# Adding the forgetting-attention bias in TensorE's accumulation instead of in VectorE's add

**Profiler page.** One profiled execution on the slowest core, in us unless ns is written; L12 is line 12 of the kernel. 1 busy time (PEld: TensorE's weight loads), 2 busy tenths in 40 slices (PEclk: granted clock), 3 DMA queues, 4 the chain that ended last, 5 costly groups with the idle time before them and its releaser, 6 DMA issues.

```text
span 1163.5 us, 14575 instructions
## 1 busy us (share of the span) xinstructions
PE 1152.0 (99%) x5424; PEld 946.3 (81%) x5424; DVE 706.5 (61%) x911; ACT 546.0 (47%) x626; POOL 51.2 (4%) x94
## 2 busy tenths in 40 slices
PE   7999999999999999999999999999999999999998
PEld 6888888878888888888888888888777888888887
DVE  5555554746787765555485556458798677555542
ACT  4444442655546454444354444346554664444440
POOL 2000000000000000000000000020241100000000
PEclk9999999999999999999999999999999999999999
DMA  9756475543444666555646555556533345655550
GB/s 287 250 185 201 181 260 193 201 145 109 154 154 144 200 188 193 184 192 217 189 146 193 183 204 186 198 160 237 197 110 121 104 140 180 212 183 182 180 181 37
DMA packets 143023, 208.29 MB, mean 179 GB/s; under 512 B 9336, under 2 KB 100616, under 8 KB 142976
## 3 DMA queue, kind: packets, MB, share of 16 engines
q1 hardware_dynamic: 139152, 197.75, 51.7%
q0 software_dynamic: 3248, 9.06, 2.3%
q10 hardware_dynamic: 576, 0.85, 0.2%
HBM read 206.56 MB, written 2.64 MB: 180 GB/s over the span
## 4 chain that ended last, share of the span: by engine, by line
PE 97%; DVE 1%; ACT 1%; DMA 1%; issue 0%; ACTq 0%; DVEq 0%
PE bank L1399 29%; PE bank L1401 29%; PE bank L1400 29%; PE bank L1507 2%; PE bank L1614 1%; PE bank L1613 1%; PE bank L1421 1%; PE bank L1626 1%; DMA const<-in_consts 1%; PE bank L1585 1%; PE bank L1654 1%; PE bank L1653 1%; PE bank L1652 0%; PE bank L1610 0%; DVE w_lo L969 0%
## 5 line engine op out<-in xcount | busy, mean ns | idle before, releaser
L969 DVE TENSOR_TENSOR w_lo<-raw,w_hi 128x2048 fp32r<-128x2048 f32 (+1 forms) x187 | 425.1, 2277 | 213.6 <-ACT w_hi L679 213.0
L1399 PE MATMUL bank<-w_hi,xT_hi 128*128 128x512 f32 (+1 forms) x1112 | 442.5, 398 | 1.5 <-DVE w_lo L969 1.5
L1401 PE MATMUL bank<-w_hi,xT_lo 128*128 128x512 f32 (+1 forms) x1112 | 432.4, 389 | 0.0
L1400 PE MATMUL bank<-w_lo,xT_hi 128*128 128x512 f32 (+1 forms) x1112 | 431.5, 388 | 0.0
L679 ACT ACTIVATE w_hi<-raw 128x2048 fp32r<-128x2048 f32 (+1 forms) x187 | 354.6, 1900 | 109.1 <-PE bank L1401 109.1
L1399 PEld LDWEIGHTS bank<-w_hi,xT_hi 128*128 128x128 f32 x1112 | 208.9, 188 | 51.0 <-issue 8.6
L1401 PEld LDWEIGHTS bank<-w_hi,xT_lo 128*128 128x128 f32 x1112 | 208.8, 188 | 44.4
L1400 PEld LDWEIGHTS bank<-w_lo,xT_hi 128*128 128x128 f32 x1112 | 209.2, 188 | 39.8
L1399 PE MATMUL bank<-w_hi,hT_hi 128*128 128x512 f32 x352 | 137.7, 391 | 0.0
L1401 PE MATMUL bank<-w_hi,hT_lo 128*128 128x512 f32 x352 | 137.0, 389 | 0.0
L1400 PE MATMUL bank<-w_lo,hT_hi 128*128 128x512 f32 x352 | 137.0, 389 | 0.0
(11 more groups left out here) (247 smaller groups left out, 731.0 us busy)
## 6 DMA issues: line engine op xcount, KB each, us to landing
raw<-in_ffn_w_gate SPq DMA_DIRECT2D x88, 512.0 KB, 4.0
raw<-in_ffn_w_up SPq DMA_DIRECT2D x88, 512.0 KB, 4.9
raw<-in_ffn_w_down SPq DMA_DIRECT2D x88, 512.0 KB, 4.1
raw<-in_w_in SPq DMA_DIRECT2D x76, 512.0 KB, 4.6
raw<-in_w_out SPq DMA_DIRECT2D x16, 512.0 KB, 4.6
raw<-in_w_branch_moba SPq DMA_DIRECT2D x4, 512.0 KB, 4.4
raw<-in_w_branch_sb SPq DMA_DIRECT2D x4, 512.0 KB, 4.4
raw<-in_w_branch_a SPq DMA_DIRECT2D x4, 512.0 KB, 4.2
```

The lines of the kernel that those rows point to most:

```text
L969: dve.tensor_tensor(w_lo[s][:, 0:n], raw[s][:, 0:n], w_hi[s][:, 0:n], ALU.subtract).then_inc(lo_done, 1)
L1399: pe.matmul(dst, st(hi), mhi, start=start, stop=False)
L1400: pe.matmul(dst, st(hi), mlo, start=False, stop=False)
L1401: return pe.matmul(dst, st(lo), mhi, start=False, stop=stop)
```

**Old kernel.**

- time before, median of 3 runs: 1165.41 us (1165.3 to 1166.85)
- time of the profiled execution: 1165.3 us
- its span in the trace: 1163.5 us
- PE busy: 1152.0 us (99%), 5424 instructions
- VectorE (DVE) busy: 706.5 us (61%)
- ScalarE (ACT) busy: 546.0 us (47%)
- GpSimd (POOL) busy: 51.2 us (4%)
- chain that ended last: PE 97%, DVE 1%, ACT 1%, DMA 1%

**Computes.**

```python
SEQ, D_MODEL, HEAD_DIM, N_HEADS_FOX = 256, 1024, 64, 8

def fox_attention(q, k, v, log_f):
    # logit[t,s] = q_t.k_s/sqrt(Dh) + sum_{s<j<=t} log f_j, causal
    cum = jnp.cumsum(log_f, axis=1).transpose(0, 2, 1)
    for start in range(0, S, Q_BLOCK):                     # Q_BLOCK = 128
        end = start + Q_BLOCK
        logits = einsum('bqhd,bkhd->bhqk', q[:, start:end], k[:, :end]) * HEAD_DIM ** -0.5
        logits = logits + cum[:, :, start:end, None] - cum[:, :, None, :end]
        logits = where(kpos <= qpos, logits, -1e30)
        p = softmax(logits)
        outs.append(einsum('bhqk,bkhd->bqhd', p, v[:, :end]))
```

**Change tried.** The negated cumulated gates are no longer sent through HBM. ScalarE writes their fp32r high part (`ncum_hi`), VectorE the rest (`ncum_lo`), and ScalarE also copies an 8x8 identity to `pick`. For each fox head TensorE adds the row of that head to the scores in PSUM: a column of `pick`, broadcast to 8x128, is the stationary operand and a row block of `ncum_hi` or `ncum_lo` the moving one. There are four such fp32r matmuls for each of eight heads (two of 128 columns, two of 256), placed behind the two fp32 score matmuls that they accumulate to. VectorE adds the causal mask in one operation, as for the other heads. The bank of the cumulated gates now counts as read by VectorE, in the slot behind its product. GpSimd's transfers and mask additions are gone, and with them ScalarE's wait before it writes gate rows over the tiles.

```diff
--- before.py
+++ after.py
@@ -131,7 +131,7 @@
         for slot, kind, what in items_of(b):
             it = Item()
             it.b, it.slot, it.kind, it.what, it.i, it.m = b, slot, kind, what, i, m
-            it.reader = "a" if kind in ("TR", "IX", "CU") else "d"
+            it.reader = "a" if kind in ("TR", "IX") else "d"
             reads[it.reader] += 1
             it.read = reads[it.reader]
             if kind == "IX":
@@ -235,16 +235,7 @@
         toep = mb("toep", [P, NH, SEQ])
         hg = mb("hg", [P, 4])
 
-        ncum = mb("ncum", [NH, SEQ])
-
-
-        def cum_bias(h):
-
-            return gate[:, h // 2 % 2, NB * (h // 4) + SEQ * (h % 2):NB * (h // 4) + SEQ * (h % 2 + 1)]
-
-        def cum_plain(h):
-
-            return y[1][:, h // 4, P * (h % 4):P * (h % 4 + 1)]
+        ncum_hi, ncum_lo, pick = (mb(n, [NH, w], F32R) for n, w in (("ncum_hi", SEQ), ("ncum_lo", SEQ), ("pick", NH)))
 
 
         at = [0]
@@ -333,9 +324,7 @@
         head_read = sem("head_read")
         indexed = sem("indexed")
         y_hi = sem("y_hi")
-        cum_out = sem("cum_out")
-        cum_in = sem("cum_in")
-        cum_masked = sem("cum_masked")
+        cum_hi = sem("cum_hi")
         tri_in = sem("tri_in")
         tri_done = sem("tri_done")
         gated = sem("gated")
@@ -370,7 +359,6 @@
 
         bias_row = nc.dram_tensor("bias_row", [NH, SC], F32).ap()
         bias_rows = nc.dram_tensor("bias_rows", [NH, P, SC], F32).ap()
-        cum_rows = nc.dram_tensor("cum_rows", [NH, SEQ], F32).ap()
 
 
         ffn_w = [("ffn1_w_gate", "ffn1_w_up", "ffn1_w_down"), ("ffn2_w_gate", "ffn2_w_up", "ffn2_w_down"),
@@ -622,25 +610,6 @@
                     pool.dma_start(bfor, a["b_forget_2"].partition_broadcast(P)).then_inc(mix_in, 16)
 
 
-            cu = [it for it in ITEMS[1] if it.kind == "CU"][0]
-            last_ix = [it for it in ITEMS[1] if it.kind == "IX"][-1]
-            pool.wait_ge(read_a, cu.read)
-            pool.dma_start(cum_rows, ncum[:]).then_inc(cum_out, 16)
-            pool.wait_ge(cum_out, 16)
-            pool.wait_ge(squared, 12)
-            for half in range(2):
-                pool.dma_start(gate[:, :, half * NB:(half + 1) * NB],
-                               cum_rows[4 * half:4 * half + 4, :].rearrange("(t h) s -> t (h s)", t=2)
-                               .partition_broadcast(P)).then_inc(cum_in, 16)
-            pool.wait_ge(cum_in, 32)
-            for h in range(NH):
-                pool.tensor_tensor(cum_bias(h).rearrange("p (k s) -> p k s", k=2),
-                                   cum_bias(h).rearrange("p (k s) -> p k s", k=2),
-                                   causal[:, 0:P].rearrange("p (o s) -> p o s", o=1).to_broadcast([P, 2, P]),
-                                   ALU.add).then_inc(cum_masked, 1)
-            pool.wait_ge(read_a, last_ix.read)
-            pool.dma_start(y[1][:].rearrange("p t (h s) -> p (t h) s", s=P),
-                           cum_rows[:, 0:P].partition_broadcast(P)).then_inc(cum_in, 16)
             pool.wait_ge(evac_act, 24)
             chain = [0]
 
@@ -810,9 +779,6 @@
                             mv(xg[:, tt, c0:c0 + HW], src[:], True)
 
                 def gate_rows(j):
-                    fox = [it for it in HEADS if it.what[0] == "fox"]
-                    if j < 8:
-                        act.wait_ge(read_d, fox[4 * (j - 6) + 3].read)
                     for tt in range(TT):
                         wait_chunk(act, ph, j, tt)
                         act.activation(gate[:, tt, (j - 6) * NB:(j - 5) * NB], bank[2 * (j % 2) + tt][:], ACT.Copy,
@@ -821,12 +787,15 @@
                 def turn(it):
 
                     name, tt = it.what if it.kind == "TR" else ("cu", 0)
+                    if name == "cu":
+                        act.activation(pick[:], const[0:NH, C_ID:C_ID + NH], ACT.Copy)
                     act.wait_ge(scored, it.i + 1)
                     S = bank[4 + it.i % 2]
                     t = slice(tt * P, (tt + 1) * P)
                     full = S[:].rearrange("p (k t) -> p k t", k=4)
                     if name == "cu":
-                        ins = act.activation(ncum[:], S[0:NH, 0:SEQ], ACT.Copy, scale=-1.0)
+                        act.activation(ncum_hi[:], S[0:NH, 0:SEQ], ACT.Copy, scale=-1.0).then_inc(cum_hi, 1)
+                        return
                     elif name == "kk":
                         act.activation(dkT[:, t], S[:, 0:P], ACT.Copy, scale=hg[:, 3:4])
                         ins = act.activation(ikT[:, t], S[:, P:2 * P], ACT.Copy)
@@ -1184,15 +1153,8 @@
                     kind, h = it.what
                     if kind == "dsa":
                         dve.wait_ge(bias_ready, h + 1)
-                    if kind == "fox":
-                        dve.wait_ge(cum_masked, h + 1)
-                        dve.wait_ge(cum_in, 48)
-                        ends = [z.rearrange("p (k s) -> p k s", s=P)[:, 0:3:2, :] for z in (s[:], S[:, 0:SC])]
-                        dve.tensor_tensor(ends[0], ends[1], cum_bias(h).rearrange("p (k s) -> p k s", k=2), ALU.add)
-                        dve.tensor_tensor(s[:, P:2 * P], S[:, P:2 * P], cum_plain(h), ALU.add).then_inc(read_d, 1)
-                    else:
-                        dve.tensor_tensor(s[:], S[:, 0:SC], soft[h % 2][:] if kind == "dsa" else causal, ALU.add)\
-                            .then_inc(read_d, 1)
+                    dve.tensor_tensor(s[:], S[:, 0:SC], soft[h % 2][:] if kind == "dsa" else causal, ALU.add)\
+                        .then_inc(read_d, 1)
                     dve.wait_ge(read_d, it.read)
                     k = 2 * (it.m % 8)
                     dve.tensor_reduce(rowmax[:, k:k + 1], s[:, 0:P], AX_X, ALU.max)
@@ -1286,6 +1248,11 @@
                     link(dve.tensor_tensor(sel[:, c], sel[:, c], cs, ALU.add))
                     link(dve.tensor_scalar(sel[:, c], sel[:, c], -1.0, -NEG, ALU.add, ALU.mult))
                     dve.tensor_tensor(sel[:, c], sel[:, c], causal[:, c], ALU.add).then_inc(selected, 1)
+
+                def cum_lo(it):
+                    dve.wait_ge(cum_hi, 1)
+                    dve.scalar_tensor_tensor(ncum_lo[:], bank[4 + it.i % 2][0:NH, 0:SEQ], -1.0, ncum_hi[:],
+                                             ALU.mult, ALU.subtract).then_inc(read_d, 1)
 
                 def y_turned(it):
                     br, tt = it.what
@@ -1343,6 +1310,8 @@
                             soften(it)
                         if it.kind == "IX" and d == 2:
                             accumulate(it)
+                        if it.kind == "CU" and d == 1:
+                            cum_lo(it)
                         if it.kind == "TY" and d == 1:
                             y_turned(it)
                     if slot == 44:
@@ -1606,7 +1575,18 @@
                     pe.wait_ge(read_a, max(t.read for t in ITEMS[b] if t.kind == "TR" and t.what[0] == need))
                     S = score_bank(it)
                     q, k, _ = operands(it)
-                    if kind == "sb":
+                    if kind == "fox":
+
+
+                        pe.wait_ge(read_d, next(t.read for t in ITEMS[b] if t.kind == "CU"))
+                        one = pick[:, h:h + 1].to_broadcast([NH, P])
+                        pe.matmul(S[:, 0:P], q[:, 0:P], k[:, 0:P], start=True, stop=False)
+                        pe.matmul(S[:, 0:P], one, ncum_hi[:, 0:P], start=False, stop=False)
+                        pe.matmul(S[:, 0:P], one, ncum_lo[:, 0:P], start=False, stop=True)
+                        pe.matmul(S[:, P:SC], q[:, P:SEQ], k, start=True, stop=False)
+                        pe.matmul(S[:, P:SC], one, ncum_hi[:], start=False, stop=False)
+                        pe.matmul(S[:, P:SC], one, ncum_lo[:], start=False, stop=True).then_inc(scored, 1)
+                    elif kind == "sb":
                         pe.matmul(S[:, 0:SEQ], k[:, 0:P], q, start=True, stop=True)
                         pe.matmul(S[:, SEQ:SC], k[:, P:SEQ], q[:, P:SEQ], start=True, stop=True).then_inc(scored, 1)
                     else:
```

**Forecast.** TensorE was taken to bound the kernel at the fox heads: 0.36 plus 0.17 us is 0.53 us a head, 4.2 us for eight, plus 0.3 us for weight loads, 4.5 us slower: 1169.9 us, range 1167.2 to 1172.4.

**Effect.** Change in run time: +0.57%.

| | before | after |
|---|---|---|
| time, median | 1165.97 us (1165.3 to 1166.85) | 1172.81 us (1171.43 to 1174.17) |
| span of the profiled execution | 1163.5 us | 1170.9 us |
| PE busy | 1152.0 us, 5424 instructions | 1160.1 us, 5456 instructions |
| VectorE busy | 706.5 us | 704.1 us |
| GpSimd busy | 51.2 us | 43.1 us |

The ratio is 1.0057 (95% interval 1.0045 to 1.007): slower by 6.8 us. The forecast was 1169.9 us, 4.5 us above the 1165.41 us known then; the time lies 0.4 us above the forecast's upper bound of 1172.4 us.

What follows compares the result with a forecast made beforehand.

Steps and rivals of the forecast that it cites:

- TensorE bounds the stretch, the work taken from the others is worth nothing: Fox heads: PE busy all 40.00 us, so removing GpSimd's work, HBM transfers and VectorE's second add gives close to nothing.
- the forecast's way to the other side: Fox heads: type changes free, TensorE's short waits vanish; 2.9 us less about 0.9, 1167.4 us; within 0.2% had 0.13.
- No new wait for the bank of the gates: New VectorE operation, one slot behind its product: the bank is wanted about a slot later, so no new wait.
- The products by their columns, 0.36 us a head and 0.3 us in all for weight loads: Four fp32r products a head: 0.06 us per 128 columns, 0.12 per 256; short products can't hide weight loads, some 0.3 us.
- One more change from fp32 to fp32r and back, 0.17 us a head: New products split a head's two fp32 products: 0.07 us more up to the first fp32 product, 0.10 us behind them.

**Why the direction was right and the size too small.**

**The main cause.** The change made the kernel 6.8 us slower (1172.81 against 1165.97 us, ratio 1.0057, interval 1.0045 to 1.007) because TensorE, the engine that sets the end, got four more short products for each of eight heads, and because these use 8 rows of the array between products that use 64 and 128. A head's stretch on TensorE grew from 1.19 to 2.16 us. (A head is measured from its first score product to the second projection product behind it.) Of the 0.97 us, 0.45 us are the four products, measured by giving them the 64 rows of the score products between which they stand, which took a head down to 1.64 us and the kernel to 1168.51 us. The other 0.52 us are three more changes of the number of rows in use, 0.17 us each: five a head (128, 64, 8, 64, 8, 128) instead of two. Times eight that is 3.6 us and 4.2 us.

**TensorE bounds the stretch, the work taken from the others is worth nothing: right.** With the bias products left out, and GpSimd's transfers, its mask additions and VectorE's second add still gone, the kernel took 1165.82 us, ratio 1.0005 (0.9995 to 1.0014) to the kernel before. TensorE's waits for VectorE in this mixer were 0.7 and 0.6 us there, as in the kernel before, so the forecast's way to the other side, that such waits vanish with GpSimd's work, is not what happened either. In the changed kernel, where TensorE gets to the first of them 8 us later, that one is gone.

**No new wait for the bank of the gates: right.** Among TensorE's waits in the trace after the change none is for the new VectorE operation that frees it.

**The products by their columns, 0.36 us a head and 0.3 us in all for weight loads: somewhat too small.** Together that was 0.40 us a head; it was 0.45 us. The 0.06 us that the prediction took for 128 columns was read where the weight loads of the two products lie 0.17 us apart (305.80 and 305.97 us), as products of 384 columns run before them. The loads of two short products in a row follow each other 0.11 us apart (842.78 and 842.89 us in the first head); with 0.11 us in place of 0.06 us the sum would be 0.46 us. No run changes that load alone, so this reason is argued. The Trainium skill, "TensorE: Matmul & The Clock Gate", section "LDWEIGHTS (loading the stationary operand)", puts a load in ns at its number of columns divided by 1.2, whatever the rows, from which 107 ns for 128 columns is an estimate. The 0.11 us of these traces, with 8, 64 and 128 rows, agree.

**One more change from fp32 to fp32r and back, 0.17 us a head: the step that failed.** The cost was real but put down to the wrong thing, and so counted wrong. The prediction had seen that a projection product lasts 0.31 us ahead of an fp32 score product and 0.34 us behind one, where it reckoned with 0.24 us, and read the change of type there. At the same places the rows go from 128 to 64 and back. The trace of the kernel before already told the two apart: where an fp32 product on 128 rows follows an fp32r one on 128 rows, it starts 0.23 us behind it, no later than a projection product does, with its weights loaded ahead; on 64 rows it starts after 0.32 us, and its load only with it.

In the runs, with the bias products on 64 rows the types change just as often and a head loses 0.52 us of its 2.16 us; with 8 rows and the two fp32 products side by side the types change as seldom as before, and a head still takes 1.98 us. Counted by rows, the change adds not one pair but three changes, so the term of 0.17 us a head measured 0.52 us. The price was too small as well: a pair costs not 0.17 us but 0.34 us, because part of it lies where the prediction hadn't looked. On the way out the last short product is followed after 0.21 us when the rows go from 8 to 128, and after 0.12 us with the bias products on 128 rows; only the rest is in the first projection product, 0.33 us against 0.23 us. The direction did not come out right by luck all the same: the four products without any added change of rows still made the kernel slower (1168.51 us, ratio 1.0031, interval 1.0018 to 1.0043).

**What the cost consists of.** At a change of rows the weight load isn't ahead: it starts with its own product, as at 842.78, 843.14 and 843.77 us in the first head, where the loads of the projection products run a full product, 0.23 us, ahead. The Trainium skill, "TensorEngine Tiling (Array Packing)", section "Tiling Modes", says that a change of tiling mode, not of the tile alone, drains TensorE, and lists modes of 128, 64 and 32 rows. This case agrees as to where the cost stands: 64 rows between 64 rows are free of it, and so are 128 between 128. That it is a drain is not shown, and how the 0.17 us divide between draining and loading can't be read from these traces. The heads with odd numbers use partitions 64 to 127 and the even ones 0 to 63, the bias products always 0 to 7, and both kinds of head take the same 1.18 to 1.19 us before and 2.16 to 2.17 us after, so it makes no difference here whether the 8 rows lie among the 64. A border between 64 rows and the other 64 is in none of the runs. The columns of the stationary operand count too: the product that makes the cumulated gates, with 128 rows but 8 columns, starts 0.32 us behind a projection product, with its load; in the run with the bias products on 64 rows it has 128 columns and starts after 0.23 us, with its load a full product ahead.

**What stays open.** Eight heads at 0.97 us are 7.8 us; with a stall of 0.3 us more ahead of the fourth head and 0.9 us less behind the eighth, where a wait for VectorE is gone, that is 7.2 us. The spans of the two profiled executions differ by 7.4 us and the medians by 6.8 us, which is within what the runs scatter (2.7 us after the change). What a border costs by its kind was not measured beyond the sizes 8, 64 and 128.

**What to carry to other kernels.**

Work moved to the engine that sets the end was paid in full here, however small: count it there by instructions and by what stands on either side, not by columns alone. A short product on few rows between products on more rows costs 0.17 us at each border and 0.11 us of its own here; padded with zero weights to the rows of its neighbours it keeps only the second price. Before an extra cost at a border between two kinds of instruction is put down to one difference, look in the same trace for a border where only that difference is there: here the trace before had both, 0.23 us where only the type changes and 0.32 us where the rows do.

**What the runs showed that was not expected.**

- Contracting over 64 partitions instead of 8 made a kernel faster, by 0.52 us a head, with the same products: 1168.51 against 1172.81 us.
- fp32r products between fp32 products on the same 64 rows show no cost for the change of type: behind the first score product (fp32, 128 columns) the next start comes after 0.24 us with 64 rows, after 0.41 us with 8 or 128.
- The columns of the stationary operand act like the rows on the way in: behind a projection product 8 columns instead of 128 start after 0.32 us instead of 0.23 us, with 128 rows on both sides.
- A loss of 0.18 us a head can be read from one trace to 0.01 us, as seven heads agree to that, where the times of the runs have intervals of 2 to 4 us.
